# Taking two groups of discarded matrix products out of a hybrid decoder step

## The diff under test

Two of the calls of `keep_clock` are taken out: the one behind the first chunk's Gram products in the delta rule's first round (4 products), and the one between the sum of the mixer's squares and the first product with `w_gate` (6 products). Nothing else is changed. The two are all calls of the function.

```
@@ -1678,8 +1678,6 @@
                 next_t(hi, 4)
             if new is not None:
                 gram(new)
-            if new == 0:
-                keep_clock(pe, m, ps[:, out], 4)
             if lo is not None:
                 lower_times_t(lo, 2)
             if hi is not None:
@@ -2333,7 +2331,6 @@
                 pe.wait_ge(mix_squared, f // 3 + 1)
             last = pe.matmul(side[:, 0:TOK], m.ones[:], sq[:, f], start=(f == 0), stop=(f == KD - 1))
         last.then_inc(mix_summed, 1)
-        keep_clock(pe, m, ps[:, 5], 6)
         first_columns(st.gate[0], gate_bank(0))
         for f in range(KD):
             if f in (0, KD // 2):
```

## The program it belongs to

```
def gated_delta_rule(q, k, v, g, beta, s0):     # chunks of tokens
    lower = where(strict, einsum(kb, kc) * decay, 0)
    tmat = triangular_solve(lower + eye, eye)   # inverse of every chunk's matrix
    ...
    S, o = lax.scan(step, s0, ...)              # state from chunk to chunk

mix = concatenate([y_a, y_b, y_c], axis=-1) @ w_out
x = x + rmsnorm(mix, g_post_mix)
h = rmsnorm(x, g_pre_ffn)
f = (silu(h @ w_gate) * (h @ w_up)) @ w_down
x = x + rmsnorm(f, g_post_ffn)
```

## Baseline

| | |
|---|---|
| time, median of 3 | 578.99 us (578.61 to 597.67) |
| the profiled execution's own time | 581.12 us |
| its span on the slowest core (core 1) | 579.3 us; 567.0 to 579.3 over the cores |
| TensorE products (PE), busy | 520.6 us, 90% of the span |
| VectorE, ScalarE, GpSimd, busy | 257.2, 155.7, 152.5 us |
| mean granted TensorE clock of the cores | 0.944 to 0.958 |
| products of `w_gate` and `w_up` (L2306) | 76.7 us, idle before them 0.0 us |
| products of the output and `w_down` (L2271) | 40.9 us |
| products of `keep_clock` (L190) | 20 instructions of 592 ns (median), 8 from 240.1 us on, 12 from 444.0 us on |

### Its profile

How to read it: one execution, slowest core, us unless ns; L and a number is a source line. 1 busy time by engine, 2 the same in 40 slices (tenths; PEclk the granted TensorE clock), 3 DMA queues, 4 the chain that set the end, 5 groups by cost and what they waited for, 6 DMA issues and landing times.

```text
span 579.3 us, 12892 instructions; the slowest of 8 cores (567.0 to 579.3 us)
## 1 busy us (share of the span) xinstructions
PE 520.6 (90%) x5593; PEld 482.3 (83%) x5593; DVE 257.2 (44%) x602; ACT 155.7 (27%) x295; POOL 152.5 (26%) x143
## 2 busy tenths in 40 slices
PE   1799897999997999668999989898799999999994
PEld 1699697999997999458888878765488999999994
DVE  2865248554457040536666665434464410110113
ACT  3644334132042213313333324223321301000011
POOL 0270155111001332467566752007300000000000
PEclk9999987999997999988899999876899999999998
DMA  8677042111113215222222022307549999999600
GB/s 196 213 158 201 10 93 71 39 37 37 37 36 75 74 36 152 72 66 81 62 70 72 17 88 90 117 1 211 204 122 289 295 300 302 297 308 301 223 1 36
DMA packets 61473, 73.74 MB, mean 127 GB/s; under 512 B 5323, under 2 KB 52056, under 8 KB 61413
## 3 DMA queue, kind: packets, MB, share of 16 engines
q1 hardware_dynamic: 58779, 68.27, 40.0%
q0 software_dynamic: 2336, 4.17, 2.9%
q10 hardware_dynamic: 302, 0.49, 0.2%
HBM read 71.66 MB, written 1.33 MB: 126 GB/s over the span
## 4 chain that ended last, share of the span: by engine, by line
PE 35%; issue 9%; POOL 6%; DVE 5%; ACT 1%; DMA 1%; POOLq 0%; DVEq 0%
PE last_ps L2306 13%; PE last_ps L2271 9%; PE last_ps L1558 3%; PE last_ps L1580 2%; PE last_ps L1631 2%; POOL at_s_values L182 1%; POOL dl_beta_decay L1371 1%; PE last_ps L190 1%; PE last_ps L1635 1%; ACT dl_x L1282 1%; POOL df_decay L1348 1%; DVE df_blocks L1431 1%; DVE dl_lt L1483 1%; PE last_ps L2316 1%; PE last_ps L1661 1%
## 5 line engine op out<-in xcount | busy, mean ns | idle before, releaser
L2306 PE MATMUL last_ps<-mf_h,st_raw 128*128 128x129 f32 x672 | 76.7, 274 | 0.0
L2306 PEld LDWEIGHTS last_ps<-mf_h,st_raw 128*128 128x128 f32 x672 | 75.8, 191 | 0.0
L863 PE MATMUL pc_main<-h_hi,in_whi 128*128 128x342 f32 x216 | 47.7, 329 | 0.5 <-ACT own L890 0.5
L863 PE MATMUL pc_main<-h_lo,in_whi 128*128 128x342 f32 x216 | 46.0, 321 | 0.0
L863 PE MATMUL pc_main<-h_hi,in_wlo 128*128 128x342 f32 x216 | 45.7, 320 | 0.0
L715 POOL TENSOR_TENSOR in_wlo<-in_raw,in_whi 128x1024 fp32r<-128x1024 f32 x9 | 21.4, 2376 | 89.8 <-ACT in_whi L877 89.8
L2271 PE MATMUL last_ps<-mf_hid,st_raw 128*128 128x129 f32 x352 | 40.9, 275 | 0.0
L2271 PEld LDWEIGHTS last_ps<-mf_hid,st_raw 128*128 128x128 f32 x352 | 40.1, 192 | 0.0
L1431 DVE COPY_PREDICATED df_blocks<-c_levels,last_ps 128x384 f32<-128x384 int32 x32 | 18.9, 590 | 45.5 <-PE last_ps L1580 44.9
L863 PEld LDWEIGHTS pc_main<-h_lo,in_whi 128*128 128x128 f32 x216 | 36.7, 190 | 0.0
L863 PEld LDWEIGHTS pc_main<-h_hi,in_whi 128*128 128x128 f32 x216 | 36.0, 191 | 0.8 <-issue 0.7
(11 more groups left out here) (434 smaller groups left out, 969.6 us busy)
## 6 DMA issues: line engine op xcount, KB each, us to landing
st_raw<-in_w_gate SPq DMA_DIRECT2D x11, 1024.0 KB, 13.8
st_raw<-in_w_up SPq DMA_DIRECT2D x11, 1024.0 KB, 16.2
st_raw<-in_w_down SPq DMA_DIRECT2D x11, 1024.0 KB, 14.6
in_raw<-in_w_in SPq DMA_DIRECT2D x19, 512.0 KB, 4.8
d_rows<-delta_rows SPq DMA_DIRECT2D x16, 384.0 KB, 3.8
ld_x<-in_x_rows SPq DMA_DIRECT2D x8, 512.0 KB, 7.1
st_raw<-in_w_out SPq DMA_DIRECT2D x4, 1024.0 KB, 6.9
bias<-c_rows SPq DMA_DIRECT2D x6, 512.0 KB, 3.8
```

What stands on the lines that cost most here:

```text
L863: last = pe.matmul(wide_of(s)[:, g], a[:, k], c[:, k, group(g)], start=(k == 0 and n == 0), stop=(k == KD - 1 and n == 2))
L2306: mm = pe.matmul(ps[:, bank, f * TOK:(f + 1) * TOK], st.raw[n][:, k, f * P:(f + 1) * P], h2[:, k], start=(k == 0), stop=(k == KD - 1))
```

## On the chip

Change in run time: +1.7%.

| | before | after |
|---|---|---|
| time, median of 10 runs | 585.55 us (578.61 to 638.22) | 593.79 us (586.07 to 609.35) |
| ratio, with 95% interval | | 1.0171 (1.0095 to 1.0246) |
| span of the profiled execution, slowest core | 579.3 us (core 1) | 589.3 us (core 0) |
| spans over the cores | 567.0 to 579.3 us | 572.8 to 589.3 us |
| mean granted TensorE clock over the cores | 0.944 to 0.958 | 0.925 to 0.939 |

A forecast was written before the change was run, and what follows sets the result against it. TensorE, with next to no idle time from the mixer's output product on, was taken to set the end, and GpSimd's chain to pass on most first-round loss. -0.25 + 1.6 + 0.6 gave about +2 us, 581.0 us; range 578.5 to 584.0.

The forecast's parts named there:

- the products cost next to nothing: Last stage: the twelve products' 5.15 us of the chain is no gain; the next product waits for the first normalised tile.
- the gain of 0.25 us there: Last stage: without the discarded products, the next product begins after the first multiply, freeing about 0.25 us.
- the loss of the last stage: Last stage: the clock falls in about 4.9 us of idle time; dense products lose 0.5 to 2.5 us, likeliest 1.6.
- the first round's 0.6 us: Delta rule's first round: the clock falls before 247.02, so 24 products take 1.55 instead of 0.92 us, +0.6.
- the fall that follows now comes anyway: First round, behind the 24 slowed products: the later clock fall already present was expected either way, with no added loss.
- The sum: Whole kernel: -0.25 + 1.6 + 0.6, about +2 us, giving 581.0 us.

## Looking back

### Why the prediction was wrong

**The cause.** With both groups of products out, TensorE's clock stands at 1.2 GHz from the delta rule's first round into its third, 23.9 us without a break on the slowest core, instead of two falls of 3.4 us; five groups of 24 products that wait for each other take 1.54 us each instead of 0.92, and the delta rule, from its first inverse product to its last output product, takes 147.4 us instead of 144.2 (medians of eight cores). In the last stage of that core the clock falls in an idle time of 4.96 us; over the cores the time from the first product with `w_gate` to the second sum of squares is 5.8 us instead of 3.6. With the first group alone taken out the kernel was 0.73% slower, with the second alone 0.42%, with both 1.14% (1.71% in the first comparison). With three more products in the first round instead, the clock stayed at 2.4 GHz in these rounds on a core where the first inverse product began as early as before; the five groups took 0.91 to 0.92 us each there, and the delta rule took 137.3 to 142.3 us on cores 0 to 3. Cores whose clock was low from about 1 us ahead of the first Gram product show it most plainly: with the first round's four products kept it was back 6 us behind that product (two cores), without them after 26 us (three cores).

**Right: the products cost next to nothing.** The chain of waits put 5.15 us on the last stage's products, and the prediction held that this was no gain, since the next product waits for the first normalised tile anyway. The chain of the kernel before (start us, us, engine, line):

```profile
444.19 5.15 PE last_ps L190 x12
```

The next product began 6.9 us behind the first sum of squares with the products and without.

**Too large: the gain of 0.25 us there.** The prediction let the next product begin that much earlier, at the end of the first of eight multiplies on ScalarE, taken at their mean of 0.33 us. Before, the product began 0.58 us behind the first multiply's start, after 0.54: so the tile set its start to within some 0.04 us, and no more was gained.

**Right in mechanism, a little small: the loss of the last stage.** Forecast was a fall of the clock in the idle time that costs 1.6 us, within 0.5 to 2.5; by the stretches of the cores it is 1.6 to 2.4, median 2.2. The forecast counted on a clock that is low for 3.3 us or somewhat more; it was low for 3.4 us on three cores, which lost 1.6 to 1.7, and for 6.8 us on five, which lost 2.1 to 2.4. TensorE makes nothing good later: from the second sum to the end took 126.6 us before and after. The Trainium skill (TensorE: Matmul & The Clock Gate, "HAM oscillation — how this bites in real kernels") tells of a kernel whose waits for data let the clock fall, so that the work behind each wait began slow; this trace agrees, with 32 products taking 5.98 us instead of 3.78.

**Wrong: the first round's 0.6 us.** This is the step that failed. The prediction let the clock fall earlier, made one group of products pay 0.6 us, and then took the clock's course of the kernel before from there on ("the fall that follows now comes anyway"). The 0.6 us came as said: GpSimd's first product that releases the next chunk began at 10.6 us instead of 10.0. But the clock did not come back. Before, it rose again 12.4 us behind the first Gram product; after, at 26.2, and four more groups paid 0.6 us each, 2.4 us that the sum had not: about 3.2 us by the medians of the cores in place of 0.6. An earlier fall was treated as one fall moved, where it changed the later ones. The rows to see it were in the trace of before: on two of its cores the fall began at 8.8 us instead of the 8.9 to 9.1 of five others, the clock then stayed low to 25.9, and the delta rule took 147 us, about as long as on seven of the eight cores without the products. One of them, core 4, whose first Gram product began at 227.92 (windows: stretch, length, TensorE busy, granted clock, DMA share, GB/s):

```profile
237.00:240.00 3.00, 2.83 (x36) 0.50 0.04 11
240.00:243.00 3.00, 2.41 (x40) 0.50 0.47 130
243.00:246.00 3.00, 2.31 (x42) 0.50 0.00 1
246.00:249.00 3.00, 1.68 (x28) 0.50 0.02 5
249.00:252.00 3.00, 1.97 (x36) 0.50 0.59 168
```

The prediction went by the clock of the slowest core alone, where it had come back.

The Trainium skill (TensorE: Matmul & The Clock Gate, "Part 1: The HAM clock gate") says of the low clock that "the default state is throttled, and activity releases the throttle". The trace of the kernel after agrees as far as the clock of its slowest core fell in idle times of 6.80 and 4.96 us and rose behind products; but on the core just shown it stood at 0.50 through 15 us in which TensorE was busy 1.68 to 2.83 of each 3 us. The Trainium skill (TensorE: Matmul & The Clock Gate, "Terms") puts the penalty at about the throttled time times the share of the clock that is withheld, here half, by which 23.9 us would cost about 12 us and the two falls of before 3.4, so the change some 8.5 us, an estimate. Measured are 3.2 us; in the first 5.4 us of the low time TensorE was idle, and it also waited between the groups.

**The sum.** In place of about +2 us, the stretches give 3.2 + 2.2, about 5.4 us; the two comparisons of times gave 1.71% (0.95 to 2.46), about 9.9 us, and 1.14% (0.49 to 1.79), 6.6 us, the latter from two runs. The first lies higher; in its profile the slowest core had one more fall of the clock, 53.5 to 60.4 us behind its first Gram product, and its delta rule took 151.2 us instead of 147.4. Between the two profiled slowest cores the spans differ by 10.0 us: 7.1 in the delta rule, 2.7 in the attention and the output projection, 2.2 in the last stage, less 2.0 ahead of the first Gram product. That further falls on the slowest core make up what the first comparison has above 5.4 us is argued, not shown, and the cause of the 2.7 us stays open.

### What to carry to other kernels

A product that nobody reads can be worth its place where TensorE would otherwise wait for another engine, and its cost is read from what the next product waits for, not from its share of the chain of waits. When a change alters when the clock falls, follow the clock through all the work that comes after, and read every core of the trace of before: one core may already show the course that the others will take. Products of this kind have to be sized for the low clock as well: seven of them took 6.28 us on a core with 2.4 GHz and 8.37 us on one where they began at 1.2 GHz, and there the first inverse product began 9.9 us behind the first Gram product instead of 7.7.

### What the runs showed of the hardware

A difference of a tenth of a microsecond went with another course of the clock. In the kernel before, falls that began 8.9 to 9.1 us behind the first Gram product lasted 3.4 us on five cores; two that began at 8.8 lasted 17.1 us, with the same work behind them. With the last stage's products alone taken out it was the same: four falls that began at 8.9 to 9.1 lasted 3.4 us, one at 8.7 lasted 17.1. On the eighth core of the kernel before the clock was low from 1.5 to 4.9 us, while the discarded products ran, and no fall came at 9 us. In the long falls TensorE went on with products, busy 2.41 of 3 us in one stretch and 1.68 in another, and the granted clock stayed at 0.50. Late in the delta rule of the kernel before (core 1) it even stood at 0.50 from 372 to 384 us with TensorE recorded as busy for 3.00 of every 3 us. What decides between the courses was not tried.
